# Attention steps of two key blocks by 256 queries, with PSUM's eight banks shared out anew

### What is the reference?

```python
u = rms_norm(x, g_mix_pre) @ w_mix_in
# 4 heads of differential attention: two score maps each (head size 64), values of 128
s = einsum('bqhcd,bkhcd->bhcqk', q_blk, k) * scale          # scale = 64 ** -0.5
p = softmax(s + bias)                                        # bias = -slope_h * |t - s|
o = (p[:, :, 0] - lam * p[:, :, 1]) @ v                      # then RMSNorm
x = x + rms_norm(concat(y_conv, y_att) @ w_mix_out, g_mix_post)
g, v = split(dwconv3(rms_norm(x, g_ffn_pre) @ w_ffn_up, conv_w, conv_b))   # 2 x 2816 channels
x = x + rms_norm((silu(g) * v) @ w_ffn_down, g_ffn_post)
```

### What does the change do?

A step now has two blocks of 128 keys against 256 queries, so that there are again 1024 steps. Scores alternate between banks 0, 1 and 2, 3, and a step's scores are computed up to two steps ahead; sums have banks 4 and 5; everything beside takes turns on 6 and 7, and the pacing starts a group only where a bank was last used in an earlier step. There are four probability tiles in place of three. The exponential is two instructions off the diagonal, one on it. The gate's middle tap moves to VectorE except in windows 7 and 8. VectorE empties the sums at the end of its step. Bounds and tables of distances follow the 256 queries.

```diff
-NSIDE = 28
+NSIDE = 30
-NPT = 3
+NPT = 4
 # Steps
-                left = list(range(4 * qc))
-                right = list(range(4 * qc + 4, 32))
+                for half in range(2):
+                    own = 4 * qc + 2 * half
+                    sides = [("l", list(range(0, own, 2))), ("r", list(range(own + 2, 32, 2)))]
...
+def place(g):
+    return g // 128, g // 32 % 4, g // 16 % 2
...
-    return 4 + i * 125 // 32
+    return 2 + 4 * i
 # next_group(step, free), pace
+        w, i = divmod(left["d"], 24)
+        more = w < NWIN and i % 3 > 0 and (i % 3 == 1 or w + 1 == NWIN or self.done(("n1", w + 1, 0), step, 2 + i // 6))
+        if more and not free:
+            left["d"] += 1
+            return "d", w, i
+        if not free:
+            return None
...
+                    free = [(ended[b], b) for b in ended if b != held and ended[b] < step]
+                    key, k = self.next_group(step, len(free) > 0), 0
...
-            ring = (7, 2, 3) if step < 128 * NCH else (7, 2, 3, 0, 1, 4, 5, 6)
+            ring = (6, 7) if step < 128 * NCH else (6, 7, 0, 1, 2, 3, 4, 5)
...
     def score(g):
-        return PS[:, 0:1024]
+        return PS[:, 1024 * (g % 2):1024 * (g % 2) + 1024]
 # pe_qk
-            if g > 0:
-                e.wait_ge(a_ex, g)
+            if g > 1:
+                e.wait_ge(a_ex, 2 * (g - 1))
-            for m in range(2):
-                ins = e.matmul(score(g)[:, 512 * m:512 * (m + 1)], kT[h][64 * m:64 * (m + 1), kb * 128:(kb + 1) * 128],
-                               qb[qc % 2][64 * m:64 * (m + 1), h, :], start=True, stop=not diag, skip_group_check=diag)
+            for u in range(2):
+                k0 = 128 * (ST.kb[g] + u)
+                for m in range(2):
+                    ins = e.matmul(score(g)[:, 512 * m + 256 * u:512 * m + 256 * u + 256], kT[h][64 * m:64 * (m + 1), k0:k0 + 128],
+                                   qb[qc % 2][64 * m:64 * (m + 1), h, 256 * half:256 * half + 256],
+                                   start=(u == 0), stop=not diag, skip_group_check=True)
             if diag:
                 for m in range(2):
-                    e.matmul(score(g)[:, 512 * m:512 * (m + 1)], dg, pen[:, x:x + 512], start=False, stop=False, skip_group_check=True)
-                    ins = e.matmul(score(g)[:, 512 * m + lo:512 * m + hi], dg, pen[:, 896 + x + lo:896 + x + hi],
-                                   start=False, stop=True, skip_group_check=True)
+                    for u in range(2):
+                        ins = e.matmul(score(g)[:, 512 * m + 256 * u:512 * m + 256 * u + 256], pen[:, 384 + 128 * h:512 + 128 * h],
+                                       pen[:, 128 - 128 * u:384 - 128 * u], start=False, stop=True, skip_group_check=True)
 # pe_pv
+            for u in range(2):
+                e.wait_ge(a_ex, 2 * g + (2 if ST.kind[g] == "d" else u + 1))
+                for m in range(2):
+                    if u == 0 and ST.first[g] and ST.phase[g] > 0:
+                        e.wait_ge(v_ev, 2 * (ST.phase[g] - 1) + m + 1)
+                    for s in range(2):
+                        ins = e.matmul(obank(m, s), pT[g % NPT][:, m, 256 * u + 128 * s:256 * u + 128 * s + 128], vt[:, ST.kb[g] + u, h, 0:129],
+                                       start=(ST.first[g] and u == 0 and s == 0), stop=(ST.last[g] and u == 1), skip_group_check=True)
 # pe_program and act_step: scores and exponential of step + 2 in place of step + 1
 # act_exp
-            e.activation(pT[g % NPT][:, :, :], src, AF.Exp, bias=bias, scale=0.125).then_inc(a_ex, 1)
+            for u in range(2):
+                kb = ST.kb[g] + u
+                bias = tcol((T_BL + h * NSIDE + own - kb - 1) if ST.kind[g] == "l" else (T_BR + h * NSIDE + kb - own - 2))
+                e.activation(pT[g % NPT][:, :, 256 * u:256 * u + 256], src[:, :, 256 * u:256 * u + 256],
+                             AF.Exp, bias=bias, scale=0.125).then_inc(a_ex, 1)
...
-                if kind == "g":
+                if kind == "g" and alone(wi):
                     act_mid(e, key, g0, a_g)
 # VectorE: one function for the taps of gate and up
+        def dve_taps(e, key, t, col, c, mid):
+            ...
+            if alone(w):
+                e.wait_ge(mid, 22 * (w - NCH + 1) + j + 1)
+            else:
+                e.wait_ge(p_f, BE.count[key])
+                if had is not None:
+                    e.wait_ge(l_at, had + 1)
+                e.tensor_scalar(t, o[:, 1:n - 1], pcol(P_FW + col * 3 + 1), pcol(P_FB + col), op0=ALU.mult, op1=ALU.add).then_inc(v_cv, 1)
+                c += 1
+                e.wait_ge(v_cv, c)
             e.scalar_tensor_tensor(t, o[:, 0:n - 2], pcol(P_FW + col * 3 + 0), t, op0=ALU.mult, op1=ALU.add).then_inc(v_cv, 1)
             e.wait_ge(v_cv, c + 1)
             e.scalar_tensor_tensor(t, o[:, 2:n], pcol(P_FW + col * 3 + 2), t, op0=ALU.mult, op1=ALU.add).then_inc(v_cv, 1)
 # dve_step
-            if step < ST.n and ST.last[step]:
-                dve_evac(e, ST.phase[step], (step // 32) % 4)
 ... the step's taps, copies and mixes ...
+            if step < ST.n and ST.last[step]:
+                dve_evac(e, ST.phase[step])
```

More of the change, by code:

```diff
@@ L27 @@
 NCB = 384
-NSIDE = 28
-T_BL, T_BR, T_FL, T_FR = 0, 4 * NSIDE, 8 * NSIDE, 8 * NSIDE + 16
-NTAB = 8 * NSIDE + 32
-NPEN = 2 * 896 + 512
+NSIDE = 30
+T_BL, T_BR, T_FL, T_FR = 0, 4 * NSIDE, 8 * NSIDE, 8 * NSIDE + 8
+NTAB = 8 * NSIDE + 16
+NPEN = 384 + 512
 SLOPES = [2.0 ** (-2.0 * (h + 1)) for h in range(4)]
@@ L80, in const_tables @@
             tab[:, T_BR + h * NSIDE + dist - 1] = -SLOPES[h] * (128 * dist + p - 127)
[L81 to L86, removed]
+        for s in range(2):
+            tab[:, T_FL + h * 2 + s] = np.exp(-SLOPES[h] * (128 * s + p))
+            tab[:, T_FR + h * 2 + s] = np.exp(-SLOPES[h] * (255 - 128 * s - p))
+    dist = np.abs(np.arange(384)[None, :] - 128 - np.arange(128)[:, None])
+    pen = np.concatenate([dist] + [-8.0 * SLOPES[h] * np.eye(128) for h in range(4)], axis=1)
     return cb.astype(ml_dtypes.bfloat16), tab.astype(np.float32), pen.astype(ml_dtypes.bfloat16)
@@ L136, in __init__ @@
             for h in range(4):
-                left = list(range(4 * qc))
-                right = list(range(4 * qc + 4, 32))
[L139 to L150, removed]
+                for half in range(2):
+                    own = 4 * qc + 2 * half
+                    sides = [("l", list(range(0, own, 2))), ("r", list(range(own + 2, 32, 2)))]
+                    if qc < 4:
+                        sides.reverse()
+                    for kind, blocks in (sides[0], ("d", [own]), sides[1]):
+                        for i, kb in enumerate(blocks):
+                            self.kb.append(kb)
+                            self.kind.append(kind)
+                            self.phase.append(len(self.end))
+                            self.first.append(i == 0)
+                            self.last.append(i == len(blocks) - 1)
+                        if blocks:
+                            self.end.append(len(self.kb))
         self.n = len(self.kb)
-S_TURN = 9
+def place(g):
+    return g // 128, g // 32 % 4, g // 16 % 2
+S_TURN = 10
 LEAD, LEAD_ALONE = 4, 16
@@ L188, in __init__ @@
         for f in range(32):
-            self.put(32 * (f + 1) + S_TURN + (2 if f < 3 else 0), ("t", f, 0), 0, 8)
+            self.put(32 * (f + 1) + S_TURN, ("t", f, 0), 0, 8)
         self.pace()
@@ L201, in done, with next_group @@
         return key in self.end and self.end[key] + lag <= step
-    def next_group(self, step):
+    def next_group(self, step, free):
         left = self.left
+        w, i = divmod(left["d"], 24)
[5 more added lines that the diff above has]
+            return None
         for kind, before in (("n1", lambda w: self.done(("m", w, 7), step, 3)), ("n2", lambda w: self.done(("n1", w, 0), step, 8)),
@@ L212, in next_group @@
         w, i = divmod(left["u"], 44)
-        if w < NWIN and self.done(("n2", w, 0), step, 4) and (w == 0 or self.done(("d", w - 1, 23), step, 0)):
+        if w < NWIN and self.done(("n2", w, 0), step, 5) and (w == 0 or self.done(("d", w - 1, 23), step, 0)):
             left["u"] += 1
@@ L220, in next_group @@
         w, i = divmod(left["d"], 24)
-        if w < NWIN and self.done(("u", w, 21), step, 7) and (w + 1 == NWIN or self.done(("m", w + 1, 7), step, 0)):
+        if w < NWIN and (more or i % 3 == 0) and self.done(("u", w, 21), step, 7) and (w + 1 == NWIN or self.done(("m", w + 1, 7), step, 0)):
             left["d"] += 1
@@ L233, in pace @@
         step, credit, key, k = 128, 0.0, None, 0
+        ended, bank, held = {6: 0, 7: 0}, None, None
         while self.left["n3"] < NWIN or key is not None:
             credit = min(credit + (PACE_LAST if step // 128 == NCH - 1 else PACE), 8.0)
+            if step == 128 * NCH:
+                ended.update({b: 0 for b in range(6)})
+            for other, _, _ in self.parts.get(step, ()):
```

(158 more changed lines are left out.)

### Where does the old version spend its time?

One profiled execution on the slowest core, in us unless ns is written; L12 is line 12 of the kernel. 1 busy time (PEld: TensorE's weight loads), 2 busy tenths in 40 slices (PEclk: granted clock), 3 DMA queues, 4 the chain that ended last, 5 costly groups with the idle time before them and its releaser, 6 DMA issues.

```text
span 2847.5 us, 56001 instructions; the slowest of 8 cores (2835.1 to 2847.5 us)
## 1 busy us (share of the span) xinstructions
PE 2545.4 (89%) x18126; PEld 1295.1 (45%) x18126; DVE 1521.4 (53%) x2518; ACT 1753.2 (62%) x2124; POOL 1032.8 (36%) x971
## 2 busy tenths in 40 slices
PE   6996999978978989899899989998999899889995
PEld 2443444444444444454444444444444444444442
DVE  3552555535742476437634754565456435667582
ACT  3433777766656666666666666666666667536471
POOL 1442111014531165216512641354145314556371
PEclk9997999988979999999999999999999999989997
DMA  8446333724302532344234423432442244358572
GB/s 177 110 98 87 64 56 65 98 79 126 92 10 80 153 116 62 96 138 128 79 97 124 125 75 105 131 107 78 124 139 81 78 118 127 114 171 256 168 218 63
DMA packets 185990, 314.14 MB, mean 110 GB/s; under 512 B 27952, under 2 KB 105136, under 8 KB 184624
## 3 DMA queue, kind: packets, MB, share of 16 engines
q1 hardware_dynamic: 167024, 284.86, 34.6%
q0 software_dynamic: 18688, 25.69, 7.0%
HBM read 290.05 MB, written 65.54 MB: 125 GB/s over the span
## 4 chain that ended last, share of the span: by engine, by line
PE 64%; DVE 12%; issue 9%; ACT 7%; DMA 4%; POOL 2%; DVEq 0%; ACTq 0%; SPq 0%; POOLq 0%
PE PS L888 13%; PE PS L995 13%; PE PS L866 10%; PE PS L990 9%; PE PS L951 6%; ACT pT L1105 5%; PE PS L972 4%; PE PS L875 2%; PE PS L838 2%; DVE g L1454 2%; PE PS L836 2%; PE PS L832 2%; DVE u L1476 1%; DVE xw L1434 1%; POOL res L679 1%
## 5 line engine op out<-in xcount | busy, mean ns | idle before, releaser
L1105 ACT ACTIVATE pT<-PS,tab 128x1024 bf16<-128x1024 f32 x896 | 997.4, 1113 | 548.2 <-PE PS L866 544.6
L995 PE MATMUL PS<-h,wr 128*128 128x458 bf16 (+1 forms) x3168 | 714.2, 360 | 66.9 <-DVE g L1456 53.7
L888 PE MATMUL PS<-vt,pT 128*128 128x129 bf16 x8192 | 669.0, 226 | 4.1 <-DVE acc L1409 2.4
L888 PEld LDWEIGHTS PS<-vt,pT 128*128 128x128 bf16 x8192 | 499.9, 100 | 244.7 <-issue 203.6
L866 PE MATMUL PS<-qb,kT 64*128 64x512 bf16 x2048 | 411.4, 395 | 131.5 <-ACT pT L1105 111.6
L995 PEld LDWEIGHTS PS<-h,wr 128*128 128x128 bf16 x3168 | 288.7, 98 | 314.2 <-issue 107.8
L686 POOL TENSOR_TENSOR u<-g,u 128x456 f32<-128x456 f32 (+1 forms) x198 | 243.8, 1231 | 363.0 <-DVE u L1478 354.2
L990 PE MATMUL PS<-at,wr 128*128 128x456 bf16 (+1 forms) x1584 | 353.0, 363 | 8.6 <-POOL at L701 8.6
L866 PEld LDWEIGHTS PS<-qb,kT 64*128 64x128 bf16 x2048 | 107.0, 93 | 468.5 <-issue 452.3
L696 POOL TENSOR_SCALAR sg<-sg 128x456 f32<-128x456 f32 x154 | 215.7, 1401 | 115.1 <-ACT sg L1192 114.4
L701 POOL TENSOR_TENSOR at<-u,sg 128x456 bf16<-128x456 f32 (+1 forms) x198 | 231.2, 1168 | 44.2 <-POOL sg L696 33.5
(11 more groups left out here) (132 smaller groups left out, 2607.4 us busy)
## 6 DMA issues: line engine op xcount, KB each, us to landing
wr<-wup_s SPq DMA_DIRECT2D x396, 256.0 KB, 2.8
wr<-wdn_s SPq DMA_DIRECT2D x144, 224.0 KB, 3.5
wr<-wout_s SPq DMA_DIRECT2D x72, 256.0 KB, 7.5
wr<-wdn_s SPq DMA_DIRECT2D x72, 256.0 KB, 2.9
x_s<-xw SPq DMA_DIRECT2D x8, 1824.0 KB, 9.6
xr<-x_s SPq DMA_DIRECT2D x64, 228.0 KB, 3.3
yT<-res SPq DMA_DIRECT2D x8, 1824.0 KB, 9.2
xt<-xT SPq DMA_DIRECT2D x7, 2048.0 KB, 19.4
```

What stands on the lines that cost most here:

```text
L888: ins = e.matmul(obank(gr), pT[g % NPT][:, m, s * 128:(s + 1) * 128], vt[:, kb, h, 0:129], start=(ST.first[g] and gr % 3 == 0), stop=ST.la ...
L995: ins = e.matmul(o[:, 0:n], wt[:, k, :], h2[:, k, 0:n], start=(k == 0), stop=(k == 7))
L1105: e.activation(pT[g % NPT][:, :, :], src, AF.Exp, bias=bias, scale=0.125).then_inc(a_ex, 1)
```

### What were the times without the change?

| What | Before |
|---|---|
| Median time (3 runs, 2847.93 to 2893.77) | 2857.56 us |
| Profiled execution: time, span of its slowest core | 2849.47 us, 2847.5 us |
| Busy share: TensorE, VectorE, ScalarE, GpSimd | 89%, 53%, 62%, 36% |
| Exponential, 128x1024 from PSUM (ScalarE, L1105) | 1113 ns |
| Copy, 128x512 from PSUM (ScalarE, L1258) | 597 ns |
| Third tap of the convolution (VectorE, L1456) | 692 ns |

### Faster or slower?

Slower: a run takes 3.1% more time than it did.

The change made the kernel slower: it took 2942.36 and 2943.93 us against a median of 2853.70 us before, a ratio of 1.0312 (95% interval 1.0246 to 1.0379). The span of the slowest core rose from 2847.5 to 2942.0 us, by 94.5 us.

A forecast was written before the change was run, and what follows sets the result against it. TensorE was taken to set the pace in the 1024 attention steps, losing time to waits. The sum was 2857 - 95 - 55 + 40 + 25, about 2770 us, range 2695 to 2870.

The forecast's parts named there:

- The double scores: Attention steps: with two pairs of score banks, about 95 of 111.6 us of score-matmul waits for the exponential go.
- The distance penalty: TensorE, steps with the penalty: from 0.66 us in 128 (84 us) to 0.45 in 64 (29 us), 55 us less.
- Four narrow score matmuls: Each step's scores: four 256-column matmuls replace two of 512, doubling weight loads; 0.04 us a step, 40 us more.
- The split exponential: ScalarE, attention steps: the exponential in two halves rises from 1.11 to about 1.2 us, still off the path.
- New waits for two banks: Feed-forward: two banks in place of three, VectorE gaining gate work and sum emptyings; 25 us of new waits.
- The slow case: Up-projection: VectorE nearly full, TensorE stalls 0.4 us in some 550 steps; score loads exposed 0.1 us/step; 2910 us; 0.13 slower.

### Why was the prediction wrong?

The main cause of the slowdown is the bank that the work beside the attention steps gave up for the second pair of score banks. With that one trade undone (one score pair with scores one step ahead, three banks beside, everything else of the change kept) the kernel took 2853.85 us instead of about 2943, which is the time of the kernel before (ratio 1.0002). Most of the loss, 80 of 94.5 us of the slowest core, fell in the first 128 steps, which the forecast had not priced at all. That is about half of the 173 us between the forecast of 2770 us and the 2943 measured. Most of the other half is that new waits in the feed-forward steps ate the gains expected there.

- *The double scores save about 95 us of waits for the exponential.* Right: 111.6 us fell to 19.1, by 92 us.
- *The distance penalty costs 55 us less.* Nearly right: the 0.66 us that it was worked out from holds for half of the 128 steps, the others took 0.56 us. With 0.44 us in 64 steps after the change that is 78 to 28 us, 50 us less.
- *Four narrow score matmuls cost 40 us more than two wide ones.* Wrong: score matmuls to value matmuls took 0.32 us in both kernels, so this term is nothing. The Trainium skill, "TensorEngine Tiling (Array Packing)", section "Key Properties", says that different tiles of the array can load weights and multiply in parallel. The trace agrees for the two score maps, which are 64 rows each: eight 512-column matmuls of the convolution, on all 128 rows, take 1.89 us, the last of them 0.38 us, so by an estimate from these figures 1024 columns in sequence would take 0.43 us, more than the 0.32 us measured.
- *The split exponential rises to about 1.2 us and stays off the path.* Half right: the two halves took 1.27 us, and with one 1024-column exponential in their place the kernel was 22 us faster (2921.64 us). In the first 128 steps a bank's release stands behind the exponential in ScalarE's queue, and so the exponential is on the path there.
- *New waits for two banks cost 25 us.* This is the step that failed: it was sized for the feed-forward alone, with VectorE as the engine that frees the banks, and was too small even there (122 us, see the next point). The convolution in the first 128 steps needs four groups in four steps, and ScalarE frees most of their banks. With three banks the first group of each block of the convolution mostly took a bank filled two steps earlier; with two it took one filled a step earlier, whose emptying was still queued behind an exponential that waited for scores TensorE had just begun. That made 43.0 us of waits for one copy, and these steps took 394 us instead of 314. With only this copy moved ahead of the exponential, banks unchanged, the wait fell to 2.8 us, the 128 steps to 338 us and the kernel to 2892.83 us.
- *The slow case: VectorE is nearly full in the up-projection, so two banks stall TensorE by 0.4 us in some 550 steps, and score loads stay exposed by 0.1 us a step: 2910 us.* That 2910 lies near the measured time is luck. Put into the forecast's sum in place of its 40 and 25 us, these two terms give about 3030 us and not 2910, and neither was met: the score loads cost nothing, and VectorE was busy for at most 32 of 40 us in any stretch of these steps before and 34 after. In the feed-forward steps the up-projection's waits for VectorE rose from 54.6 to 103.7 us (not by 220), the transposes' from about 3 to 26 us, those of the first value matmuls for emptied sums from about 3 to 26 us. In all, the waits other than for the exponential rose by 122 us there (69 to 191), which ate the gains in exponential waits (89 us there) and penalty (about 44 us, 7/8 of 50): these steps ended 5 us shorter, where the forecast's terms make them some 80 us shorter. With the third bank back and one score pair, the up-projection's waits for VectorE fell to 25.9 us and the transposes' to 2 us; those for emptied sums stayed at 26 us, so these belong to the new step and not to the banks.

Of the 80 us in the first 128 steps, about 60 are more idle time of TensorE (the span of these steps less its busy time: 12.1 to 72.7 us) and 20 more busy time for nearly the same work (302 to 321 us), at a granted clock of 0.92 in place of 0.98. The clock fell and rose again many times: in stretches of 10 us, from some 20 us into these steps to their end, it was at its full 2.4 GHz in all 29 before the change, and below that for a part of 19 out of 37 after it. With only the copy moved ahead of the exponential it was 4 out of 31, the clock of these steps 0.96 and the busy time 303 us; with the third bank back it was none of 28. The Trainium skill, "TensorE: Matmul & The Clock Gate", section "A second HAM failure mode: psum-queue depth-cycling", describes matmul groups that idle briefly at every turn of the banks, and lose throughput because the clock falls and recovers again and again. This trace agrees.

Left open: the end after the last step took 374 us before and 390 to 400 in the four kernels with the new steps, at clocks of 0.88 to 0.92 against 0.93. In the changed kernel the waits for the gate's taps grew by 12 us there (3.0 to 14.7 us), which may be most of its 16 us; the rest was not taken apart.

### What carries over to other kernels?

Before a PSUM bank is moved from one use to another, go through every stage that draws on the pool, not only the one the change aims at, and ask for each group how many steps lie between the fill of its bank and its reuse. If that distance falls to one step, let the engine that empties the bank do so first in its step: here a release queued behind work that needs TensorE's newest result became 43.0 us of TensorE stalls, and putting it first gave back 56 of 80 us. A wait removed on the main path has to be weighed against what the buffer it was bought with was doing: here 92 us of waits went, and a bank in use went with them.

### What did the runs show of the hardware that was not expected?

Splitting a pair of concurrent 64-row matmuls of 512 columns into four of 256, with twice the weight loads, cost nothing (0.32 us to the next matmuls in both). Splitting a 128x1024 exponential into two of 512 columns cost 0.16 us (1.27 against 1.11 us), since each of the halves took 686 ns and they overlapped little. And 20 waits of about 2 us for one copy, spread over 128 steps, were most of what brought the granted clock of a busy stage from 0.98 to 0.92: with them nearly gone (2.8 us in all) it was 0.96.
